# Head sums and rotation partners of the local projections as float32r products of two parts

## Chip, cores and metric

One core of a Trainium2 chip runs the whole kernel. The metric is device time of one launch in microseconds, the median of three runs. The profile is one more execution of the same program, taken by the hardware profiler.

## What is computed

One inference step of a two-layer trunk on 512 prompt tokens and 8 x 4 sample tokens (544 token columns). Each layer projects the normed input once and feeds three branches, which are gated, projected and merged. The change lies in branch C, in what happens to its queries and keys right after the projection:

```
def rms_norm(x, w):
    xf = x.astype(jnp.float32)
    return xf * lax.rsqrt(jnp.mean(xf * xf, axis=-1, keepdims=True) + NORM_EPS) * w.astype(jnp.float32)

def rope(x, pos):
    ...
    x1, x2 = x[..., :half], x[..., half:]
    return jnp.concatenate([x1 * cos - x2 * sin, x2 * cos + x1 * sin], axis=-1)
...
    cq, ck, cv = [u.reshape(b, t_len, C_GROUPS, C_HEADS, HEAD_DIM) for u in jnp.split(c_qkv, 3, axis=-1)]
    cq = rope(rms_norm(cq, lp['c_qnorm']), pos)
    ck = rope(rms_norm(ck, lp['c_knorm']), pos)
```

Heads have 64 channels; there are 3 groups of 6 heads.

## The kernel before

The kernel runs the two layers in a loop and each layer in stages. The stage here is the first part of `stage_windows`. Its 27 units (`C_UNITS`) are tiles of 128 channels (two heads) by 544 tokens, in the order q, k, v of one pair of heads, then of the next; the 544 tokens are two halves of 272 columns.

**Projection.** `channel_tile` (L411) makes a unit with 48 float32r products: weights and input are each split in a rounded high part and a rest, and high x high, rest x high and high x rest are added up. The weights come in chunks of 512 KB through a ring; ScalarE casts each to its high part (`weights_hi`, L381), then VectorE subtracts to get the rest (`weights_lo`, L391). Both are done for unit n + 2 while n is handled, into two alternating buffers. The products go to one of two pairs of PSUM banks.

**Norm and rotation of a q or k unit n.** ScalarE copies the product, scaled by the norm's weight, to `raw` (L2137) and its square to `squ` (L2140). After tile n + 1, TensorE multiplies `squ` with `bones` (1 where two channels are of one head, L2094) and `raw` with `partner` (1 where channel differs by 32 in its head, L2098): the sums of squares of each head, and each channel's partner in the rotation. Both matrices and both inputs are fp32. VectorE makes the variance from the sums (L2176), partner times sine (L2181), adds raw times cosine (L2184), which GpSimd has made in place of `raw` (L2202), then makes the rest of the weights of two units ahead, the reciprocal (L2189) of the root that ScalarE took (L2150), and the final product (L2192, `finished`).

**Transposes.** After tile n and the sums of n - 1, TensorE turns the k unit n - 3 and the v unit n - 2 to token rows (L2110, five transposes each); ScalarE copies them out (L2158, L2159) and SP stores them.

**Order of the work.** Every engine walks the units in order through its own queue and waits on semaphores. `AUX` numbers the auxiliary products (sums, partners, transposes) in the order in which TensorE makes them; number i uses pair i % 2 of PSUM banks 4 to 7, and `aux_begin` waits until number i - 2 has been read out (`aux_taken`, raised by VectorE behind the variance and behind the sine product, by ScalarE behind the copies). Per group of q, k, v there are six: sum and partner of q, transposes of the k and v before, sum and partner of k. `raw` and `squ` have two buffers each, by n % 2. On ScalarE the copy of a k unit waits for the transposes of the v unit two before, which read its buffer; the square of a q unit waits for `finished` of the k unit two before.

Of the kernel before, what the change touches and what calls it, by code (L numbers as in the profile page):

```python
# [14 lines left out]
F32 = mybir.dt.float32  # L15
F32R = mybir.dt.float32r
I32 = mybir.dt.int32
ALU = mybir.AluOpType
# [4 lines left out]
P = 128  # L23
# [11 lines left out]
NT = SEQ + NDEC  # L35
HALF = NT // 2
# [47 lines left out]
C_UNITS = [(g, p, which) for g in range(C_GROUPS) for p in range(3) for which in range(3)]  # L84
# [1899 lines left out]
def stage_windows(nc, c, e):  # L1984
# [3 lines left out]
    ps, K = e.ps, e.K  # L1988
# [6 lines left out]
    c2 = ExitStack()  # L1995
    cos, sin = [e.sb(k, [P, NT], c=c2) for k in ROTATION]
    nw = e.sb("c_norm_w", [P, 2], c=c2)
    raw, squ = [[e.sb(f"c_{n}{i}", [P, NT], c=c2) for i in range(2)] for n in ("raw", "squared")]
    turned_k = [e.sb(f"c_k_tok{i}", [P, 5, P], c=c2) for i in range(2)]
    split = e.Split(list(range(*PLAN["proj_c"])), c2, P)  # L2000
    (const_in, raw_done, sq_done, aux_mm, var_done, root_done, cos_done, sin_done, rot_sum, finished, copied) = [e.sem("c_" + s) for s in
        ("const_in", "raw", "square", "aux_mm", "var", "root", "cos", "sin", "rot_sum", "finished", "copied")]
# [11 lines left out]
    AUX = {}  # L2014
    for n in range(len(C_UNITS) + 2):
        if 1 <= n <= len(C_UNITS) and C_UNITS[n - 1][2] < 2:
            AUX["sum", n - 1] = len(AUX)
            AUX["partner", n - 1] = len(AUX)
        for u in turns_at(n):
            AUX["turn", u] = len(AUX)  # L2020
    N_QK = [sum(which < 2 for _, _, which in C_UNITS[:n]) for n in range(len(C_UNITS) + 1)]
# [3 lines left out]
    def aux(i):  # L2025

        return ps[:, 4 + 2 * (i % 2):6 + 2 * (i % 2)]
# [23 lines left out]
    with nc.Block() as block:  # L2051
# [30 lines left out]
        @block.tensor  # L2082
        def _(pe):
            def aux_begin(kind, n):
                i = AUX[kind, n]
                if i >= 2:
                    pe.wait_ge(aux_taken[i % 2], i // 2)
                return aux(i)

            def norms_and_partners(n):  # L2090
                pe.wait_ge(sq_done, N_QK[n + 1])
                o = aux_begin("sum", n)
                for h in range(2):
                    last = pe.matmul(o[:, h, 0:HALF], K["bones"][:, :], squ[n % 2][:, h * HALF:(h + 1) * HALF], start=True, stop=True)  # L2094
                last.then_inc(aux_mm, 1)
                o = aux_begin("partner", n)
                for h in range(2):
                    last = pe.matmul(o[:, h, 0:HALF], K["partner"][:, :], raw[n % 2][:, h * HALF:(h + 1) * HALF], start=True, stop=True)  # L2098
                last.then_inc(aux_mm, 1)

            def turn(n):
                _, _, which = C_UNITS[n]
                if which == 1:
                    pe.wait_ge(finished, N_QK[n + 1])
                else:
                    pe.wait_ge(raw_done, n + 1)
                src = destination(n) if which == 1 else raw[n % 2]
                o = aux_begin("turn", n)
                for i, (t0, m) in enumerate(TOK_TILES):
                    last = pe.transpose(o[0:m, i // 4, i % 4 * P:(i % 4 + 1) * P], src[:, t0:t0 + m], e.ident[:, :])  # L2110
                last.then_inc(aux_mm, 1)

            for n in range(len(C_UNITS) + 2):
                if n < len(C_UNITS):
                    split.channel_tile(pe, split.chunks[n], 0)
                if 1 <= n <= len(C_UNITS) and C_UNITS[n - 1][2] < 2:
                    norms_and_partners(n - 1)
                for u in turns_at(n):
                    turn(u)

        @block.scalar
        def _(a):
            split.weights_hi(a, 0)
            split.weights_hi(a, 1)
            a.wait_ge(const_in, 16 * 6)
            for n in range(len(C_UNITS) + 2):
                if n < len(C_UNITS):
                    which = C_UNITS[n][2]
                    o = e.unit_wait(a)[:, :, 0:HALF]
                    if n >= 2:  # L2130
                        if C_UNITS[n - 2][2] < 2:
                            a.wait_ge(aux_mm, AUX["partner", n - 2] + 1)
                            a.wait_ge(rot_sum, N_QK[n - 1])
                        else:
                            a.wait_ge(aux_mm, AUX["turn", n - 2] + 1)
                    if which < 2:
                        a.activation(halves(raw[n % 2][:, :]), o, ACT.Identity, scale=nw[:, which:which + 1]).then_inc(raw_done, 1)  # L2137
                        if n >= 2 and C_UNITS[n - 2][2] < 2:
                            a.wait_ge(finished, N_QK[n - 1])
                        a.activation(halves(squ[n % 2][:, :]), o, ACT.Square).then_inc(sq_done, 1)  # L2140
                        a.wait_ge(sq_done, N_QK[n + 1])
                    else:
                        a.copy(halves(raw[n % 2][:, :]), o).then_inc(raw_done, 1)
                        a.wait_ge(raw_done, n + 1)
                    a.sem_inc(e.taken(), 1)
                    split.weights_hi(a, n + 2)
                if 1 <= n <= len(C_UNITS) and C_UNITS[n - 1][2] < 2:
                    r = squ[(n - 1) % 2]
                    a.wait_ge(var_done, N_QK[n])
                    a.activation(r[:, :], r[:, :], ACT.Sqrt).then_inc(root_done, 1)  # L2150
                for u in turns_at(n):
                    rows, cols = token_rows(u)
                    i = AUX["turn", u]
                    k = N_K[u]
                    a.wait_ge(aux_mm, i + 1)
                    if C_UNITS[u][2] == 1 and k >= 2:
                        a.wait_ge(k_stored[k % 2], 16 * (1 + DEC_BATCH) * (k // 2))
                    a.copy(rows[:, 0:4, cols], aux(i)[:, 0, :].rearrange("p (i t) -> p i t", i=4))  # L2158
                    a.copy(rows[0:NDEC, 4, cols], aux(i)[0:NDEC, 1, 0:P]).then_inc(copied, 1)  # L2159
                    a.wait_ge(copied, N_KV[u + 1])  # L2160
                    a.sem_inc(aux_taken[i % 2], 1)

        @block.vector
        def _(v):
            split.weights_lo(v, 0)
            split.weights_lo(v, 1)
            v.wait_ge(const_in, 16 * 6)
            for n in range(len(C_UNITS) + 1):
                u = n - 1
                rotated = n and C_UNITS[u][2] < 2  # L2170
                if rotated:
                    q = N_QK[u + 1]
                    x, r, d = raw[u % 2], squ[u % 2], destination(u)
                    i = AUX["sum", u]
                    v.wait_ge(aux_mm, i + 1)
                    v.tensor_scalar(halves(r[:, :]), aux(i)[:, :, 0:HALF], 1.0 / HD, NORM_EPS, ALU.mult, ALU.add).then_inc(var_done, 1)  # L2176
                    v.wait_ge(var_done, q)
                    v.sem_inc(aux_taken[i % 2], 1)
                    i = AUX["partner", u]
                    v.wait_ge(aux_mm, i + 1)  # L2180
                    v.tensor_tensor(halves(d), aux(i)[:, :, 0:HALF], halves(sin[:, :]), ALU.mult).then_inc(aux_taken[i % 2], 1)  # L2181
                    v.wait_ge(aux_taken[i % 2], i // 2 + 1)
                    v.wait_ge(cos_done, q)
                    v.tensor_tensor(d, d, x[:, :], ALU.add).then_inc(rot_sum, 1)  # L2184
                if n < len(C_UNITS):
                    split.weights_lo(v, n + 2)
                if rotated:
                    v.wait_ge(root_done, q)
                    v.reciprocal(r[:, :], r[:, :]).then_inc(sin_done, 1)  # L2189
                    v.wait_ge(sin_done, q)  # L2190
                    v.wait_ge(rot_sum, q)
                    v.scalar_tensor_tensor(d, d, QK_SCALE if C_UNITS[u][2] == 0 else 1.0, r[:, :], ALU.mult, ALU.mult).then_inc(finished, 1)  # L2192
            v.wait_ge(finished, N_QK[-1])

        @block.gpsimd
        def _(g):
            g.wait_ge(const_in, 16 * 6)
            for n in range(len(C_UNITS)):
                if C_UNITS[n][2] < 2:
                    x = raw[n % 2]  # L2200
                    g.wait_ge(aux_mm, AUX["partner", n] + 1)
                    g.tensor_tensor(x[:, :], x[:, :], cos[:, :], ALU.mult).then_inc(cos_done, 1)  # L2202
    c2.close()

# [3 lines left out]
    c2 = ExitStack()  # L2208
# [174 lines left out]
    c2 = ExitStack()  # L2383
# [440 lines left out]
```

## Time and profile before

| | |
|---|---|
| median of 3 runs | 2824.67 us (2823.83 to 2824.96) |
| profiled execution | 2825.71 us |
| its span, first to last instruction | 2824.1 us |
| TensorE matmuls busy | 2502.8 us, 89% |
| VectorE busy | 1257.9 us, 45% |
| ScalarE busy | 913.9 us, 32% |
| GpSimd busy | 185.8 us, 7% |

PE is TensorE (PEld its weight loads), DVE VectorE, ACT ScalarE, POOL GpSimd; PEclk is the granted TensorE clock as a share of its high level. Matmuls overlap, and their ends are modelled, so a single one's duration is longer than the distance to the next. An fp32 product is recorded as two matmuls. The stage runs twice, once a layer: the first time from about 706 to 926 us of the span, the second from about 2113 to 2334.

### The profile page before, as it was taken

To read this page: it belongs to the slowest core of one execution; us is meant where nothing else is said; L and a number is where in the kernel's file an instruction comes from. 1 tells how busy PE (TensorE), PEld (TensorE's weight loads), DVE (VectorE), ACT (ScalarE), POOL (GpSimd) and SP (SyncE) were. 2 spreads that over 40 slices of the span, in tenths; PEclk is the share of its full clock that TensorE was granted. 3 is DMA by queue.
4 is the path that set the end of the run, shared out by engine and by line. 5 is a ranking of instruction groups with operands and counts; after the bars stand their busy time and mean duration, and the time that the engine had idled before them with its cause. 6 is when DMAs were issued, how large, how long until landed. Compare 5 with 4: busy or idle time off the path is not lost. (4 is left out here: it accounts for less than half of the span.)

```text
span 2824.1 us, 57983 instructions
## 1 busy us (share of the span) xinstructions
PE 2502.8 (89%) x24330; PEld 2239.7 (79%) x24330; DVE 1257.9 (45%) x1932; ACT 913.9 (32%) x1404; POOL 185.8 (7%) x276
## 2 busy tenths in 40 slices
PE   3978989898999689999959789898989996899998
PEld 3868879675999477999958689796759985769998
DVE  4554443343666543333344644423436665433333
ACT  1432012444333443322124320124443334432221
POOL 0012110110011000000000121101101110000000
PEclk9989779999999899999979897799999998999999
DMA  4200613248223159565232006122482230686561
GB/s 142 75 17 4 218 47 101 77 124 295 71 81 91 34 129 261 187 220 200 83 120 62 18 4 221 56 91 74 146 273 79 84 95 19 156 234 224 190 229 63
DMA packets 267506, 345.53 MB, mean 122 GB/s; under 512 B 32116, under 2 KB 225878, under 8 KB 265656
## 3 DMA queue, kind: packets, MB, share of 16 engines
q1 hardware_dynamic: 245384, 328.13, 36.8%
q10 hardware_dynamic: 21856, 13.63, 1.8%
q8 instruction: 194, 3.18, 0.5%
q14 instruction: 72, 0.59, 0.1%
HBM read 322.65 MB, written 102.68 MB: 151 GB/s over the span
## 5 line engine op out<-in xcount | busy, mean ns | idle before, releaser
L411 PE MATMUL ps<-x_hi,w_hi 128*128 128x272 f32 x2304 | 685.8, 298 | 47.3 <-DVE w_lo L391 40.6
L411 PE MATMUL ps<-x_hi,w_lo 128*128 128x272 f32 x2304 | 676.7, 294 | 0.0
L411 PE MATMUL ps<-x_lo,w_hi 128*128 128x272 f32 x2304 | 675.5, 293 | 0.0
L411 PEld LDWEIGHTS ps<-x_hi,w_hi 128*128 128x128 f32 x2304 | 446.4, 194 | 59.0 <-issue 36.6
L391 DVE TENSOR_TENSOR w_lo<-ring,w_hi 128x1024 fp32r<-128x1024 f32 (+4 forms) x194 | 254.5, 1327 | 466.4 <-ACT w_hi L381 445.2
L411 PEld LDWEIGHTS ps<-x_lo,w_hi 128*128 128x128 f32 x2304 | 446.5, 194 | 0.9
L411 PEld LDWEIGHTS ps<-x_hi,w_lo 128*128 128x128 f32 x2304 | 445.6, 193 | 0.0
L381 ACT CAST w_hi<-ring 128x1024 fp32r<-128x1024 f32 (+4 forms) x194 | 214.1, 1126 | 174.1 <-PE ps L447 62.6
L460 PE MATMUL ps<-w_hi,x_hi 128*128 128x256 f32 (+1 forms) x480 | 137.0, 286 | 13.7 <-DVE x_lo L2777 13.7
L460 PE MATMUL ps<-w_hi,x_lo 128*128 128x256 f32 (+1 forms) x480 | 137.4, 286 | 0.0
L460 PE MATMUL ps<-w_lo,x_hi 128*128 128x256 f32 (+1 forms) x480 | 136.4, 284 | 0.0
L2189 DVE RECIPROCAL c_squared<-c_squared 128x544 f32<-128x544 f32 x36 | 127.7, 3547 | 3.1 <-ACT c_squared L2150 3.1
L999 POOL TENSOR_TENSOR inv_lm<-inv_lt,levels 128x256 f32<-128x256 f32 (+1 forms) x82 | 59.7, 754 | 980.9 <-DVE inv_lt L1054 909.4
L428 PE MATMUL ps<-x_hi,w_hi 128*128 128x272 f32 x352 | 108.9, 309 | 7.6 <-DVE w_lo L391 3.9
L2725 ACT ACTIVATE gate<-ps 128x544 f32<-128x544 f32 x48 | 30.0, 625 | 244.3 <-PE ps L411 244.2
L428 PE MATMUL ps<-x_hi,w_lo 128*128 128x272 f32 x352 | 102.0, 290 | 0.0
L428 PE MATMUL ps<-x_lo,w_hi 128*128 128x272 f32 x352 | 101.9, 289 | 0.0
L447 PE MATMUL ps<-y_hi,w_hi 128*128 128x272 f32 x352 | 101.3, 288 | 0.0
L447 PE MATMUL ps<-y_hi,w_lo 128*128 128x272 f32 x352 | 101.2, 287 | 0.0
L447 PE MATMUL ps<-y_lo,w_hi 128*128 128x272 f32 x352 | 100.9, 287 | 0.0
L460 PEld LDWEIGHTS ps<-w_hi,x_hi 128*128 128x128 f32 (+1 forms) x480 | 85.1, 177 | 14.6 <-DVE w_lo L391 14.1
L2202 POOL TENSOR_TENSOR c_raw<-c_raw,rot_cos 128x544 f32<-128x544 f32 x36 | 48.7, 1352 | 597.6 <-PE ps L2098 597.6
(383 smaller groups left out, 4583.4 us busy)
## 6 DMA issues: line engine op xcount, KB each, us to landing
ring<-in_w_in_dram SPq DMA_DIRECT2D x44, 1024.0 KB, 5.4
ring<-in_w_in_dram SPq DMA_DIRECT2D x62, 512.0 KB, 4.2
c_rows<-in_cache_c_kv_dram SPq DMA_DIRECT2D x40, 768.0 KB, 13.7
out_c_kv_sample_dram<-in_cache_c_kv_dram SPq DMA_DIRECT2D x16, 1524.0 KB, 17.0
pages_early<-in_cache_b_k_dram SPq DMA_DIRECT2D x80, 256.0 KB, 3.8
pages_early<-in_cache_b_v_dram SPq DMA_DIRECT2D x80, 256.0 KB, 5.7
c_rows<-in_cache_c_kv_dram SPq DMA_DIRECT2D x32, 384.0 KB, 10.1
pages_more<-in_cache_b_k_dram SPq DMA_DIRECT2D x32, 256.0 KB, 3.8
```

The source lines that it names most:

```text
L381: a.copy(self.w[0][:, i % 2, k, 0:w], weights(a, n)[:, k, 0:w]).then_inc(self.w_hi, 1)
L391: v.tensor_tensor(self.w[1][:, i % 2, k, 0:w], weights(v, n)[:, k, 0:w], hi, ALU.subtract).then_inc(self.w_lo, 1)
L411: last = pe.matmul(o[:, half, 0:HALF], self.w[w][:, i % 2, k, c * P:(c + 1) * P], self.x[x][:, k, half * HALF:(half + 1) * HALF], start=(k ...
L428: last = pe.matmul(ps[:, half, 0:HALF], self.w[w][:, i % 2, k, c * P:(c + 1) * P], self.x[x][:, k, half * HALF:(half + 1) * HALF], start=( ...
L447: last = pe.matmul(o[:, half, 0:HALF], self.w[w][:, i % 2, k, c * P:(c + 1) * P], y[x][:, k0 + k, half * HALF:(half + 1) * HALF], start=(k ...
L460: last = pe.matmul(o[0:m, 0, 0:CHUNKS[n][2]], self.x[x][:, k, t0:t0 + m], self.w[w][:, i % 2, k, 0:CHUNKS[n][2]], start=(k == 0 and j == 0 ...
L999: g.tensor_tensor(lm[0:m, :].rearrange("p (i t) -> p i t", t=c), lt[0:m, :].rearrange("p (i t) -> p i t", t=c), mk, ALU.mult).then_inc(poo ...
L2189: v.reciprocal(r[:, :], r[:, :]).then_inc(sin_done, 1)
L2202: g.tensor_tensor(x[:, :], x[:, :], cos[:, :], ALU.mult).then_inc(cos_done, 1)
L2725: a.activation(halves(gate[:, u % 2]), e.pair(u)[:, :, 0:HALF], func).then_inc(e.products_taken[u % 2], 1)
```

## The change

The two fp32 products of a q or k unit become float32r products. `raw` and `squ` are each split in a rounded high part (a cast on ScalarE) and a rest (a subtraction on GpSimd), in one buffer each; `bones` and `partner`, whose entries are 0 and 1, are cast once a layer. TensorE adds up the products of both parts in PSUM. The partner is now made ahead of the sum, on TensorE and in the numbering `AUX`. The casts stand on ScalarE ahead of the release of the tile's PSUM pair and of the cast of weights. The subtractions stand on GpSimd ahead of the cosine product, which now waits for them instead of the partner product. The one buffer of the parts is written again only after the last sum that read it.

```
     for n in range(len(C_UNITS) + 2):
         if 1 <= n <= len(C_UNITS) and C_UNITS[n - 1][2] < 2:
+            AUX["partner", n - 1] = len(AUX)
             AUX["sum", n - 1] = len(AUX)
-            AUX["partner", n - 1] = len(AUX)
...
             def norms_and_partners(n):
-                pe.wait_ge(sq_done, N_QK[n + 1])
+                pe.wait_ge(const_hi, 2)
+                pe.wait_ge(raw_lo, N_QK[n + 1])
+                o = aux_begin("partner", n)
+                for h in range(2):
+                    for k in range(2):
+                        last = pe.matmul(o[:, h, 0:HALF], partner_r[:, :], raw_parts[k][:, h * HALF:(h + 1) * HALF], start=(k == 0), stop=(k == 1))
+                last.then_inc(aux_mm, 1)
+                pe.wait_ge(squ_lo, N_QK[n + 1])
                 o = aux_begin("sum", n)
                 for h in range(2):
-                    last = pe.matmul(o[:, h, 0:HALF], K["bones"][:, :], squ[n % 2][:, h * HALF:(h + 1) * HALF], start=True, stop=True)
-                last.then_inc(aux_mm, 1)
-                o = aux_begin("partner", n)
-                for h in range(2):
-                    last = pe.matmul(o[:, h, 0:HALF], K["partner"][:, :], raw[n % 2][:, h * HALF:(h + 1) * HALF], start=True, stop=True)
+                    for k in range(2):
+                        last = pe.matmul(o[:, h, 0:HALF], bones_r[:, :], squ_parts[k][:, h * HALF:(h + 1) * HALF], start=(k == 0), stop=(k == 1))
                 last.then_inc(aux_mm, 1)
...
             split.weights_hi(a, 1)
+            a.copy(bones_r[:, :], K["bones"][:, :]).then_inc(const_hi, 1)
+            a.copy(partner_r[:, :], K["partner"][:, :]).then_inc(const_hi, 1)
...
                         if C_UNITS[n - 2][2] < 2:
-                            a.wait_ge(aux_mm, AUX["partner", n - 2] + 1)
+                            a.wait_ge(aux_mm, AUX["sum", n - 2] + 1)
...
                         a.activation(halves(squ[n % 2][:, :]), o, ACT.Square).then_inc(sq_done, 1)
+                        if N_QK[n]:
+                            a.wait_ge(aux_mm, max(AUX["sum", m] for m in range(n) if C_UNITS[m][2] < 2) + 1)
+                        a.wait_ge(raw_done, n + 1)
+                        a.copy(raw_parts[0][:, :], raw[n % 2][:, :]).then_inc(raw_hi, 1)
                         a.wait_ge(sq_done, N_QK[n + 1])
+                        a.copy(squ_parts[0][:, :], squ[n % 2][:, :]).then_inc(squ_hi, 1)
...
                     v.wait_ge(aux_mm, i + 1)
+                    v.wait_ge(squ_lo, q)
                     v.tensor_scalar(halves(r[:, :]), aux(i)[:, :, 0:HALF], 1.0 / HD, NORM_EPS, ALU.mult, ALU.add).then_inc(var_done, 1)
...
-                    g.wait_ge(aux_mm, AUX["partner", n] + 1)
+                    q = N_QK[n + 1]
+                    if q > 1:
+                        g.wait_ge(aux_mm, max(AUX["sum", m] for m in range(n) if C_UNITS[m][2] < 2) + 1)
+                    g.wait_ge(raw_hi, q)
+                    g.tensor_tensor(raw_parts[1][:, :], x[:, :], raw_parts[0][:, :].bitcast(F32), ALU.subtract).then_inc(raw_lo, 1)
+                    g.wait_ge(squ_hi, q)
+                    g.tensor_tensor(squ_parts[1][:, :], squ[n % 2][:, :], squ_parts[0][:, :].bitcast(F32), ALU.subtract).then_inc(squ_lo, 1)
+                    g.wait_ge(raw_lo, q)
                     g.tensor_tensor(x[:, :], x[:, :], cos[:, :], ALU.mult).then_inc(cos_done, 1)
```

## Rows read from the trace of the kernel before

**Rows 1.** The page: busy us, share of the span, instructions of each engine.

```profile
PE 2502.8 (89%) x24330; PEld 2239.7 (79%) x24330; DVE 1257.9 (45%) x1932; ACT 913.9 (32%) x1404; POOL 185.8 (7%) x276
```

**Rows 2.** Busy time by stretches (us, instructions), granted clock, share of DMA, GB/s.

```profile
core 0: us, PE busy (x) PEld busy (x) DVE busy (x) ACT busy (x) POOL busy (x), PEclk, DMA share, GB/s
805.00:835.00 30.00, 29.83 (x225) 28.61 (x224) 20.82 (x16) 11.28 (x17) 2.70 (x2) 1.00 0.32 90
```

**Rows 3.** Timeline of VectorE (start, us, operation): variances, the last product of layer 1.

```profile
722.34 0.72 DVE L2176 TENSOR_SCALAR c_squared<-ps 128x544 f32<-128x544 f32 x1 [2.72 <-PE ps L2094]
...
744.10 0.72 DVE L2176 TENSOR_SCALAR c_squared<-ps 128x544 f32<-128x544 f32 x1 [2.18 <-PE ps L2094]
...
907.95 0.72 DVE L2176 TENSOR_SCALAR c_squared<-ps 128x544 f32<-128x544 f32 x1 [1.99 <-PE ps L2094]
...
924.08 0.73 DVE L2192 SCALAR_TENSOR_TENSOR ck<-ck,c_squared 128x544 f32<-128x544 f32 x1
```

**Rows 4.** Timeline of TensorE, 789 to 800 us, products of tiles left out.

```profile
789.80 1.08 PE L2094 MATMUL ps<-c_squared,bones 128*128 128x272 f32 x4
790.71 1.08 PE L2098 MATMUL ps<-c_raw,partner 128*128 128x272 f32 x4
791.84 0.73 PE L2110 MATMUL ps<-ident,ck 128*128 128x128 f32 x5
...
799.19 0.29 PE L411 MATMUL ps<-x_hi,w_lo 128*128 128x272 f32 x1
799.31 1.08 PE L2094 MATMUL ps<-c_squared,bones 128*128 128x272 f32 x4
```

**Rows 5.** Timeline of VectorE in the same group.

```profile
790.91 0.72 DVE L2176 TENSOR_SCALAR c_squared<-ps 128x544 f32<-128x544 f32 x1 [1.99 <-PE ps L2094]
791.83 0.72 DVE L2181 TENSOR_TENSOR cq<-ps,rot_sin 128x544 f32<-128x544 f32 x1 [0.19 <-PE ps L2098]
...
796.07 1.23 DVE L391 TENSOR_TENSOR w_lo<-ring,w_hi 128x1024 fp32r<-128x1024 f32 x1 [1.67 <-ACT w_hi L381]
797.21 3.55 DVE L2189 RECIPROCAL c_squared<-c_squared 128x544 f32<-128x544 f32 x1
...
803.70 1.22 DVE L391 TENSOR_TENSOR w_lo<-ring,w_hi 128x1024 fp32r<-128x1024 f32 x1
```

**Rows 6.** Timeline of ScalarE: k's two copies, weights' cast, square of the next q.

```profile
793.53 0.71 ACT L2137 ACTIVATE c_raw<-ps,c_norm_w 128x544 f32<-128x544 f32 x1 [5.92 <-PE ps L2110]
794.15 0.61 ACT L2140 ACTIVATE c_squared<-ps 128x544 f32<-128x544 f32 x1
794.93 1.05 ACT L381 CAST w_hi<-ring 128x1024 fp32r<-128x1024 f32 x1 [0.17 <-ACT c_squared L2140]
...
809.18 0.62 ACT L2140 ACTIVATE c_squared<-ps 128x544 f32<-128x544 f32 x1 [1.08 <-DVE ck L2192]
```

**Rows 7.** Groups by shape, whole span: count, busy us, mean ns, idle before.

```profile
L2202 POOL TENSOR_TENSOR c_raw<-c_raw,rot_cos 128x544 f32<-128x544 f32 x36 | 48.7, 1352 | 597.6 <-PE ps L2098 597.6
L1560 POOL TENSOR_SCALAR yb<-yb,prm 128x544 f32<-128x544 f32 x8 | 18.5, 2326 | 79.7 <-POOLq L232 79.7
...
L2740 ACT CAST x_hi<-merged 128x544 fp32r<-128x544 f32 x16 | 8.9, 640 | 0.0
```

**Rows 8.** Timeline of VectorE and GpSimd in another stage, 192 to 198 us.

```profile
192.46 0.42 DVE L1066 TENSOR_TENSOR inv_xt<-ident,inv_xt 128x256 f32<-128x256 f32 x1
...
196.22 0.94 POOL L999 TENSOR_TENSOR inv_lm<-inv_lt,levels 128x256 f32<-128x256 f32 x1
...
196.61 0.83 DVE L1065 TENSOR_TENSOR inv_x<-ident,inv_x 128x256 f32<-128x256 f32 x1
197.37 0.94 DVE L1066 TENSOR_TENSOR inv_xt<-ident,inv_xt 128x256 f32<-128x256 f32 x1
```

**Rows 9.** Busy time by stretches in the stages behind this one.

```profile
950.00:960.00 10.00, 7.25 (x74) 5.41 (x70) 6.74 (x36) 4.96 (x14) 0.00 (x0) 1.00 0.01 2
...
1030.00:1040.00 10.00, 7.26 (x55) 6.83 (x55) 6.01 (x13) 3.58 (x6) 0.00 (x0) 0.94 1.11 219
```

**Rows 10.** Timeline of TensorE at the stage's end, clock at its low level.

```profile
924.87 1.33 PE L2110 MATMUL ps<-ident,ck 128*128 128x128 f32 x5 [6.53 <-DVE ck L2192]
```

More of the change, by code:

```diff
@@ L1999, in stage_windows @@
     turned_k = [e.sb(f"c_k_tok{i}", [P, 5, P], c=c2) for i in range(2)]
+    raw_parts, squ_parts = [[e.sb(f"c_{n}_{k}", [P, NT], F32R, c=c2) for k in ("hi", "lo")] for n in ("raw", "square")]
+    bones_r, partner_r = [e.sb(n, [P, P], F32R, c=c2) for n in ("bones_r", "partner_r")]
+    raw_hi, squ_hi, raw_lo, squ_lo, const_hi = [e.sem("c_" + s) for s in ("raw_hi", "square_hi", "raw_lo", "square_lo", "const_hi")]
     split = e.Split(list(range(*PLAN["proj_c"])), c2, P)
```

## Prediction

> **What bounds the kernel now.** I read the page's shares first: TensorE's matmuls are busy 89% of the span, VectorE 45%, ScalarE 32%, GpSimd 7% [rows 1]. That is a mean over stages, so the local projections are read by themselves. A table by stretches shows this stage solid: TensorE busy 29.83 of 30 us, clock granted 1.00, VectorE 20.82, GpSimd 2.70 [rows 2]. A cut in TensorE's work here is therefore worth its full size, as long as nothing else is nearly as long. To see how near the others are I laid the timelines of one group (units q, k, v) side by side. I call the start of the sums' product of a q unit s. A group takes 23.41 us: seven of them lie between the variances at 744.10 and 907.95 [rows 3].
>
> TensorE: sums at 789.80, partners at 790.71, transposes at 791.84, tile v up to 799.31, then the sums of k [rows 4]. VectorE: variance at 790.91, sine product at 791.83, and from the rest of the weights at 796.07 an unbroken row of work [rows 5] that ends where ScalarE, which waited for it, squares the next q at 809.18 [rows 6]. That is a loop: sums of q, transposes, ScalarE's scaled copy of k at 793.53, its cast of weights at 794.93, VectorE's rest of them at 796.07, two reciprocals, square of the next q, its sums. From sums to square it takes 809.18 - 789.80 = 19.38 us; with the square's own 0.62 us it leaves 3.4 of the 23.41 us free. The change shortens TensorE's side and puts its new work into this loop.
>
> **The change part by part.**
>
> *TensorE's products.* An fp32 product of two halves takes 790.71 - 789.80 = 0.91 us, both kinds 1.83. Each becomes four float32r products, which follow each other at 0.12 to 0.125 us [rows 4]: 0.50 a kind, 1.00 both. Saved: 0.83 a unit, 1.66 a group, so TensorE alone would need 21.75 us. Over 18 groups that is 30 us, the most that the change could give.
>
> *Two ScalarE casts of 128x544 a unit.* The same cast elsewhere takes 0.64 us [rows 7]. Back to back, starts lie a duration less 0.09 apart (the 0.71 us copy is followed after 0.62 [rows 6]), so 0.55 each. They stand ahead of the weights' cast: from the copy of k to that cast it is 1.40 now and becomes 0.62 + 0.61 + 2 x 0.55 = 2.33. The two casts of constants at the stage's start lie in ScalarE's wait for the first tile and cost nothing; without this cover, about 0.5 us a layer (an estimate, below the 0.64 us of the wider cast).
>
> *Two GpSimd subtractions a unit, ahead of the cosine product.* No float32r result of GpSimd is in the trace. The nearest row is its fp32 product of the same size, 1.35 us; the bounds are 0.64 (ScalarE's cast of that size) and 2.33 (GpSimd with one tensor and a scalar, a mean that holds waits) [rows 7]. I take 1.35, the same engine with two tensors of the same size, and 1.31 between starts. The copy's rest starts 0.74 after its cast (0.64 and 0.1 for the signal, which from ScalarE to VectorE is 0.09: 794.93 + 1.05 to 796.07). So from the next q's square to its sums it takes 0.61 + 0.74 + 1.31 + 1.35 + 0.1 = 4.1 us, where now the square alone is waited for.
>
> *Order of partner and sum.* The auxiliary products go in turn through two pairs of PSUM banks. The transposes of k now take the pair that the variance empties, VectorE's first step, and start 0.2 us behind it: 790.91 + 0.72 to 791.84 [rows 4, 5]. With partner and sum swapped they get the partners' pair, which the sine product empties, VectorE's second step. The variance can start 0.70 after s (0.37 to the last product, its 0.29, 0.04 of signal), the sine product 0.87 later, lasting 0.72. The transposes then start at s + 2.35 instead of 0.72, and tile v is queued behind them on TensorE.
>
> *VectorE against GpSimd.* Elsewhere a 128x256 VectorE operation on two SBUF tensors takes 0.42 us, but 0.83 and 0.94 beside a GpSimd operation on two tensors, and that one grew to 0.94 as well; the first blocked one ended 0.28 us after the GpSimd operation, and the next GpSimd operation did not get ahead of it [rows 8]. The Trainium skill (SBUF — State Buffer, "Who interferes with whom") says that these two kinds of instruction exclude each other for a whole instruction, whichever began first. That speaks against this change: by the rule it comes to the 2867 us below, without it to the 2843 of the first rival. The trace agrees with the rule.
> GpSimd has one operation a unit now and gets three in a row, and the weights' rest falls into them. If the copy's cast starts at r, the second subtraction runs from r + 0.74 + 1.31 = r + 2.05 to r + 3.40, and the weights' rest is due at r + 1.10 + 1.14 = r + 2.24. It can run only at 3.40 + 0.28 - 0.42 = r + 3.26, so it is 1.02 late; in the k unit that lies on the loop. In the q unit the v weights' rest, due just ahead of the variance, is held too: it runs from s - 0.24, and 1.14 later, at s + 0.90, the variance. If VectorE gets in first by those 0.2 us, the q unit's subtraction loses the time instead, and the loop is as long within 0.1.
>
> *The loop, added up.* Variance s + 0.90, sine product 1.77 to 2.49, transposes 2.55; copy of k 1.69 later as now (793.53 - 791.84), 4.24; weights' cast 6.57; weights' rest due 7.71, runs 8.73; next square 13.11 later as now (809.18 - 796.07), 21.84; next sums 25.95. TensorE itself would be there sooner: transposes and tile v 7.47 us (799.31 - 791.84), k's products 1.00, two tiles of 6.03 ((23.41 - 9.51 - 1.83)/2; 9.51 is 789.80 to 799.31), the second of them held for its weights until 8.73 + 7.63 + 1.23 = 17.6 (7.63 is 803.70 - 796.07): ready at 23.6. It idles 1.0 us for the copy's rest, 0.8 for the square's, 2.0 for the transposes' pair and 0.5 for weights.
>
> *The clock.* TensorE would have over 4 us of gaps in 26. Elsewhere the granted clock was 1.00 in a stretch where it was busy 7.25 of 10 us, and 0.94 in one of 7.26 [rows 9], so both can come. At the low level five transposes take 1.33 us instead of 0.73 [rows 4, 10]: the two sets on the loop up to some 0.8 more, while tiles at half pace hide first in TensorE's lead of 1 us. Between 0 and 0.8 I take the middle, 0.4: 26.35 us a group.
>
> *The sum.* In the first group there are no transposes. Tile k ends at 721.22 (722.34 [rows 3] less 1.12, the distance of 790.91 from 789.80); its casts start 1.4 later, the second subtraction at about 725.2, behind the rotation's addition; the weights' rest gets in at 726.3, and 13.11 + 4.1 later, at 743.5, come the next sums, against 742.98: +0.5. Seven groups: 7 x (26.35 - 23.41) = +20.6. From the last sums the same steps, without weights, end at s + 18.1 against 18.0 now (906.83 to 924.81): +0.1. Together +21.2 a layer, +42.4 for two. The profiled execution took 2825.71 us (span 2824.1 and 1.6 around it), 1.04 above the median of the runs, which goes from 2824.67 to 2867.
>
> **The rivals.**
>
> *No contention on the loop* (20%): subtractions short enough, or signals such that the weights' rest goes first in k and last in q. Variance at 0.70, transposes 2.35, no 1.02: the loop is 24.7, 1.3 above now, +18 us, 2843 without clock loss. For it: the order hangs on 0.2 us. Against: it must fall right in both units.
>
> *The clock falls in every group and stays low* (11%): TensorE loses more than its lead, another 1 to 1.5 us a group, 2881 to 2888. For it: the gaps lie close together. Against: the stretch with 1.00.
>
> *TensorE remains the bound* (6%), the other side. It decides if the loop is under 21.75 us, that is if the 4.1 us from square to sums were about nothing, or if that square did not gate the next sums. Then 1.66 a group is kept: 2824.67 - 30 = 2795. For it: 3.4 us are free now. Against: 1.66 of them go with the faster products, and the chain of subtractions is longer than the rest.
>
> *The transposes start as early as now* (8%), because the pair is not what held them. Then the loop is 24.1 with contention, 23.1 without: 2832 or 2817, about where it is now. For it: 0.2 us is also what a change of operation could take. Against: the start follows the variance.
>
> **How the numbers follow.** My forecast holds 55%; alone it goes from 2857 (no clock loss, subtractions of 1.2) to 2880 (0.8 for the clock, subtractions of 1.6). Down to 2838 and up to 2888 it takes in the cases without contention and of the low clock, and leaves out less than 2 in 10. From no change 0.2%, 5.6 us, can be told. Faster 8% (TensorE the bound, part of the last rival), within 5%, slower 87%.
>
> **What would show it.** Right: 0.5 us for each kind of product; 25 to 27 us from variance to variance of the q units; TensorE waiting for both GpSimd subtractions of each q, and for the sine product ahead of the transposes of k; TensorE 24 to 26 of 30 us busy; some 128x1024 rests of weights at over 2 us instead of 1.23. Wrong: groups of 21.8 us with TensorE solid, subtractions well under 1 us, or transposes right behind the sums.

## The result, and the profile after

The changed kernel takes 2868.77 us (median of 4 runs, 2865.66 to 2872.20) beside 2824.25 us for the kernel before (4 runs, 2821.83 to 2824.96): ratio 1.0158, interval 1.0144 to 1.0171. It is slower by 44.5 us; 2867 had been forecast.

Where the time went is read from the stage itself. From the first variance of q to the start of the last product of k it takes 201.74 us of layer 1 before [rows 3]; after, the same rows stand at 724.37 and 948.16, which is 223.79. Layer 2 grew by 21.66 as well, so both together by 43.7 us, which is the whole difference within what the runs scatter.

The page after (busy us, share of the span, instructions), to be held against [rows 1], and a table by stretches cut at the variances of the q units, one group a row, against [rows 2]:

```profile
PE 2504.8 (87%) x24330; PEld 2248.1 (78%) x24330; DVE 1294.4 (45%) x1932; ACT 949.9 (33%) x1480; POOL 315.4 (11%) x348
```

```profile
core 0: us, PE busy (x) PEld busy (x) DVE busy (x) ACT busy (x) POOL busy (x), PEclk, DMA share, GB/s
...
798.58:825.28 26.70, 24.41 (x170) 23.87 (x170) 18.30 (x14) 10.85 (x18) 9.91 (x7) 0.87 0.23 65
...
878.30:903.94 25.64, 22.13 (x170) 21.29 (x170) 18.33 (x14) 10.85 (x18) 9.94 (x7) 1.00 0.31 86
```

Before, the stretch was solid and a group took 23.41. Now a group takes 25.61 to 26.73 us. In layer 1 it is 25.64 where the granted clock stayed at 1.00, and up to 26.7 where it was 0.87 to 0.94. VectorE and ScalarE are far from full, so no engine sets the pace; a chain through them does.

TensorE in the group from 798.58 on, its products of tiles left out, then what it waited for from 705 to 950 us (us in total, times, longest):

```profile
796.37 0.36 PE L2099 MATMUL ps<-c_raw_hi,partner_r 128*128 128x272 f32 x1
...
797.63 0.39 PE L2105 MATMUL ps<-c_square_hi,bones_r 128*128 128x272 f32 x1 [0.53 <-POOL c_square_lo L2222]
...
800.31 1.30 PE L2117 MATMUL ps<-ident,ck 128*128 128x128 f32 x5 [1.90 <-DVE cq L2196]
```

```profile
PE ps L2117 <- DVE cq L2196: 15.3, 8, 1.9
PE ps L2117 <- DVE ck L2207: 6.7, 1, 6.7
PE ps L2105 <- POOL c_square_lo L2222: 4.0, 8, 0.5
PE ps L2099 <- issue: 3.7, 6, 0.7
```

The transposes (L2117), which began 0.2 us behind the variance [rows 4, 5], now wait 1.9 us for the sine product L2196 (eight times in this layer), and the sums wait 0.5 for GpSimd's second subtraction. The wait for ck is the layer's end and was there before.

VectorE, GpSimd and ScalarE in the same group, against [rows 5, 6]:

```profile
798.58 0.71 DVE L2191 TENSOR_SCALAR c_squared<-ps 128x544 f32<-128x544 f32 x1
799.44 0.72 DVE L2196 TENSOR_TENSOR cq<-ps,rot_sin 128x544 f32<-128x544 f32 x1
...
806.11 2.31 DVE L391 TENSOR_TENSOR w_lo<-ring,w_hi 128x1024 fp32r<-128x1024 f32 x1 [5.19 <-ACT w_hi L381]
808.35 3.54 DVE L2204 RECIPROCAL c_squared<-c_squared 128x544 f32<-128x544 f32 x1
...
823.05 2.31 DVE L391 TENSOR_TENSOR w_lo<-ring,w_hi 128x1024 fp32r<-128x1024 f32 x1 [2.77 <-ACT w_hi L381]
825.28 0.71 DVE L2191 TENSOR_SCALAR c_squared<-ps 128x544 f32<-128x544 f32 x1
```

```profile
804.67 1.35 POOL L2220 TENSOR_TENSOR c_raw_lo<-c_raw,c_raw_hi 128x544 fp32r<-128x544 f32 x1 [4.83 <-ACT c_raw_hi L2153]
805.99 1.35 POOL L2222 TENSOR_TENSOR c_square_lo<-c_squared,c_square_hi 128x544 fp32r<-128x544 f32 x1
807.31 2.34 POOL L2224 TENSOR_TENSOR c_raw<-c_raw,rot_cos 128x544 f32<-128x544 f32 x1
```

```profile
793.59 0.63 ACT L2149 ACTIVATE c_squared<-ps 128x544 f32<-128x544 f32 x1 [2.39 <-DVE ck L2207]
...
802.77 0.72 ACT L2146 ACTIVATE c_raw<-ps,c_norm_w 128x544 f32<-128x544 f32 x1 [6.52 <-PE ps L2117]
...
804.97 1.06 ACT L381 CAST w_hi<-ring 128x1024 fp32r<-128x1024 f32 x1
...
820.31 0.63 ACT L2149 ACTIVATE c_squared<-ps 128x544 f32<-128x544 f32 x1 [2.12 <-DVE ck L2207]
```

A blocked instruction shows as a longer one, not as a later one: the rest of the weights takes 2.31 us instead of 1.23, and it ends 1.08 us behind the subtraction that began at 805.99. The cosine product behind that subtraction is blocked in turn (2.34 for 1.35). The loop closes: ScalarE's square at 820.31 waited for VectorE's last product of k. Its links, from sums to sums, are 2.68 to the transposes, 2.46 to the copy of k, 2.20 to the weights' cast, 1.14 to their rest, 2.24 to the reciprocal, 11.96 to the square, and about 4.0 to the next sums (793.59 to 797.63): 26.7 us.

How much VectorE was blocked in all is one row of the groups by shape: 86 rests of weights, mean 1653 ns, where it was 1223 before; 37.0 us more.

```profile
L391 DVE TENSOR_TENSOR w_lo<-ring,w_hi 128x1024 fp32r<-128x1024 f32 x86 | 142.2, 1653 | 138.6 <-ACT w_hi L381 138.5
```

### The profile page after: what moved, and what is told of

It reads as the page before. It is cut to its first block and busy times, and to the rows that moved or that the text cites. A ratio compares the mean times of both kernels' runs of the same rounds, so it can differ in the third digit from the quotient of the medians.

```text
span 2867.0 us, 58271 instructions
## 1 busy us (share of the span) xinstructions
PE 2504.8 (87%) x24330; PEld 2248.1 (78%) x24330; DVE 1294.4 (45%) x1932; ACT 949.9 (33%) x1480; POOL 315.4 (11%) x348
## 5 line engine op out<-in xcount | busy, mean ns | idle before, releaser
L391 DVE TENSOR_TENSOR w_lo<-ring,w_hi 128x1024 fp32r<-128x1024 f32 (+4 forms) x194 | 291.4, 1517 | 519.9 <-ACT w_hi L381 498.5
L411 PEld LDWEIGHTS ps<-x_hi,w_hi 128*128 128x128 f32 x2304 | 452.5, 196 | 61.2 <-issue 36.6
L2220 POOL TENSOR_TENSOR c_raw_lo<-c_raw,c_raw_hi 128x544 fp32r<-128x544 f32 x36 | 49.1, 1363 | 506.8 <-ACT c_raw_hi L2153 506.8
```

Of the source, the lines that this page charges most:

```text
L391: v.tensor_tensor(self.w[1][:, i % 2, k, 0:w], weights(v, n)[:, k, 0:w], hi, ALU.subtract).then_inc(self.w_lo, 1)
L411: last = pe.matmul(o[:, half, 0:HALF], self.w[w][:, i % 2, k, c * P:(c + 1) * P], self.x[x][:, k, half * HALF:(half + 1) * HALF], start=(k ...
L2220: g.tensor_tensor(raw_parts[1][:, :], x[:, :], raw_parts[0][:, :].bitcast(F32), ALU.subtract).then_inc(raw_lo, 1)
```

## The experiments

Each kernel's ratio is against the kernel before, timed beside it. "Group" is the mean distance of two variances of q, over seven distances in each layer; "stages" is the sum over both layers of the time from the first variance of q to the last product of k. Both are from the profiled run. What a profiled run spends outside the stages goes from 2411.6 us (e5) to 2426.9 (e11), so a total can move by some us that the stages do not show, and the group is the firmer measure. The edits are shown shortened.

| kernel | us | ratio (95%) | group | stages |
|---|---|---|---|---|
| before | 2824.25 | 1 | 23.41 | 403.5 |
| changed | 2868.77 | 1.0158 (1.0144 to 1.0171) | 26.30 | 447.2 |
| e1 sine product first | 2844.08 | 1.0082 (1.0056 to 1.0107) | 25.13 | 426.0 |
| e2 weights of k's units first | 2838.87 | 1.0053 (1.0031 to 1.0076) | 24.50 | 420.0 |
| e3 a buffer for each square | 2827.17 | 1.0012 (1.0002 to 1.0022) | 23.87 | 407.0 |
| e4 subtractions of k held | 2851.59 | 1.0098 (1.0076 to 1.0121) | 25.30 | 431.5 |
| e5 high parts only | 2821.71 | 0.9995 (0.9983 to 1.0007) | 23.78 | 408.4 |
| e6 = e1 + e2 + e3 | 2800.61 | 0.9916 (0.9901 to 0.9931) | 22.11 | 379.7 |
| e7 before, pair swapped | 2847.39 | 1.0078 (1.0060 to 1.0096) | 24.83 | 424.7 |
| e8 before, parts made, unused | 2853.17 | 1.0103 (1.0088 to 1.0119) | 25.12 | 432.3 |
| e9 before, casts alone | 2830.30 | 1.0018 (1.0004 to 1.0032) | 23.94 | 411.0 |
| e10 = e1 + e3 | 2814.96 | 0.9954 (0.9930 to 0.9978) | 22.77 | 388.3 |
| e11 = e1 + e2 | 2824.29 | 0.9994 (0.9984 to 1.0004) | 23.40 | 401.4 |

The theory is the prediction's loop, with three links that the change made longer: the pair of banks that holds back the transposes, the casts and blocked rests of weights in k's unit, the chain from a square to its sums. Its rivals are that TensorE at a lower clock is the bound, and that the added operations cost their own length wherever they stand.

**e1.** On VectorE the sine product goes ahead of the variance, so the pair that the transposes take is emptied first.

```diff
-  variance <- aux("sum");  sine product <- aux("partner")
+  sine product <- aux("partner");  variance <- aux("sum")
```

> VectorE makes the sine product ahead of the variance, so the PSUM pair that the transposes of k wait for is empty one VectorE step earlier. Loop theory (sums of q, pair emptied, transposes, copy of k, weights' cast and rest, next square, casts and subtractions, next sums): the transposes start about 1.8 us instead of 2.7 after the sums, 0.86 less a group, 7 groups and 2 layers: about -12 us, 2857. Rival, TensorE still sets the pace and is slowed only by its clock: no change, 2869. Rival, the subtractions of GpSimd alone cost it: no change.

The wait of the transposes fell from 1.9 to 1.0 us and the group by 1.17 us, 24.85 where the clock was at 1.00 (0.79 less than 25.64 for a link 0.86 shorter). The rest is clock, which fell in fewer groups, and the last group, 2.9 us shorter in each layer (0.6 of it only because its variance now stands behind the sine product). The direction and the link are the theory's; the size came out twice the 12 us expected. The stages hold 21.2 of the 24.7 us; where the others went is open.

**e2.** In k's units ScalarE casts the weights ahead of the two casts of parts.

```diff
+  if which == 1: a.wait_ge(sq_done, ...); a.sem_inc(e.taken(), 1); split.weights_hi(a, n + 2)
   a.copy(raw_parts[0], raw[n % 2]);  a.copy(squ_parts[0], squ[n % 2])
```

> In k units ScalarE casts the weights before it casts the two parts. Loop theory: the weights' cast comes 1.1 us earlier, and VectorE's rest of these weights meets no GpSimd subtraction any more (1.23 us instead of 2.3); then the root, which stands behind the two casts, holds the reciprocal, so of 2.2 us a group 1.4 is kept: about -20 us, 2849. If the long rest of weights has another cause than the subtractions, it stays at 2.3 us and 0.8 a group is kept: -11 us, 2858. TensorE as the bound: no change, 2869.

The rest of weights in k's unit is at 1.23 us again, while that of v's stays at 2.32, and the group is 1.80 us shorter: 24.2 where the clock was at 1.00, 1.44 less than 25.64, which is the 1.4 expected. In all it took off 29.9 us where 20 had been expected; the stages hold 27.2 of them. Timeline of VectorE in this kernel, the last rest of v's weights and the next of k's unit:

```profile
817.95 2.32 DVE L391 TENSOR_TENSOR w_lo<-ring,w_hi 128x1024 fp32r<-128x1024 f32 x1 [2.78 <-ACT w_hi L381]
825.84 1.23 DVE L391 TENSOR_TENSOR w_lo<-ring,w_hi 128x1024 fp32r<-128x1024 f32 x1 [3.30 <-ACT w_hi L381]
```

**e3.** Squares of q and of k have a buffer each (the two buffers there were, given out by kind instead of in turn), so the square of the next q waits for the product of the q before, not for that of k.

```diff
-  a.wait_ge(finished, N_QK[n - 1]);  a.activation(squ[n % 2], ..., ACT.Square)
+  a.wait_ge(finished, N_QK[n - 2]);  a.activation(squ[which], ..., ACT.Square)
```

> The squares of q units and of k units have a buffer each (the same two buffers, taken by kind instead of by parity), so the square of the next q does not wait for the k unit's final product. Loop theory: this cuts the loop; the next square, casts and subtractions come some 2 to 3 us earlier, and a group falls from 26.3 to about 24.2, bound by the weights for the second tile and by TensorE with its wait for the pair: about -30 us (2832 to 2842). Rival, TensorE with its lower clock sets the pace: no change, 2869. Rival, the subtractions are a cost by their own length: no change.

This opens the loop at its closing link, and alone takes 41.6 of the 44.5 us back, more than the 30 expected. A group is 23.8 us with the clock at 1.00, and all that TensorE still waits for is the pair and a rest of weights (two rows of what it waited for from 745 to 925 us):

```profile
PE ps L2117 <- DVE cq L2196: 12.5, 7, 1.8
PE ps L411 <- DVE w_lo L391: 2.5, 6, 0.4
```

So 23.8 less 1.8 and 0.4 is 21.6: TensorE is the bound, plus those two waits. A low clock as the bound is thereby out: with the same products the granted clock is 0.96 to 1.00 in five stretches of 30 us from 745 on, and in the changed kernel itself a group at 1.00 still took 25.64.

**e4.** GpSimd's subtractions of k wait until the rest of the weights is made; the subtractions themselves are all there.

```diff
+  if C_UNITS[n][2] == 1 and n + 2 < len(C_UNITS): g.wait_ge(split.w_lo, split.ready(n + 2))
   g.wait_ge(raw_hi, q);  g.tensor_tensor(raw_parts[1], ...)
```

> GpSimd's subtractions of a k unit wait until VectorE has made the rest of the weights two units ahead; nothing else moves. Contention as the cause of the long rest: it falls from 2.3 to 1.23 us in k units, the loop is 1.1 shorter, and the subtractions still end about when the k sums need them: -13 to -15 us, 2854 to 2856. If the rest is long for another reason: it stays at 2.3 us, and the time is 2869 or some us more, because the subtractions of k come 2 to 3 us later.

The rest in k's unit is at 1.23 us again, and the group is 1.00 us shorter in the mean. At a clock of 1.00 it is 25.03, only 0.61 less than 25.64. From the rest to the reciprocal it takes 1.14 us now instead of 2.24 to 2.27, so the block lay on the loop with its 1.1 us. But the subtractions, now later, push the cosine product back onto VectorE's last product of q, which takes about 1.2 us instead of 0.73, and 0.49 comes back; the other 0.4 of the 1.00 is clock. VectorE in one group:

```profile
826.91 1.23 DVE L391 TENSOR_TENSOR w_lo<-ring,w_hi 128x1024 fp32r<-128x1024 f32 x1 [4.11 <-ACT w_hi L381]
828.05 3.54 DVE L2204 RECIPROCAL c_squared<-c_squared 128x544 f32<-128x544 f32 x1
831.63 1.22 DVE L2207 SCALAR_TENSOR_TENSOR cq<-cq,c_squared 128x544 f32<-128x544 f32 x1
```

**e5.** High parts alone: no subtractions, one product a half and kind.

```diff
-  for k in range(2): last = pe.matmul(o, partner_r, raw_parts[k], ...)
+  last = pe.matmul(o, partner_r, raw_parts[0], ...)
-  g.tensor_tensor(raw_parts[1], ...);  g.tensor_tensor(squ_parts[1], ...)
```

> The changed kernel with the high parts alone: GpSimd's two subtractions and the two products with a rest per kind are left out (so the rests are missing from the sums and the partners); both casts of ScalarE, the swapped order of the pair and everything else stay. Loop theory: from the square to the sums the 4.0 us become 1.8 (the second cast's end), so 2.2 us less, and the rest of k's weights, no longer blocked behind GpSimd, gives 1.1 back; but with the square so early the rest of v's weights stands ahead of the variance, and the transposes come later by about 1.2: a group of about 24.0 us for the 26.3 of the changed kernel, in all about 2837 us. Rival, that the subtractions cost what they themselves take and block: 2 times 1.35 and 1.1 fewer per group and kind, a group at or under 22.9 us, in all 2822 or less. Rival, that the change's cost lies in the casts and the pair's order alone: about as now, 2860 or more.

The total fits the rival, the group does not: 23.45 in most distances, against 24.0 for the loop and 22.9 or less for the rival. This profiled run spent less outside the stages than any other, so the group decides, and it lies between the two. Held against the changed kernel at the same clock it is 25.64 - 23.45 = 2.2 us, where the loop gives 2.1 (2.2 and 1.1 less, 1.2 more). The 24.0 had been taken from the mean with its share of low clock (26.3 less 2.1 is in fact 24.2). TensorE has now less to do than in any other kernel here and waits longest, up to 3.0 us, for the sine product.

**e7 and e8** put one half of the change each into the kernel before.

```diff
 e7
-  AUX["sum"], AUX["partner"];  sums, then partners (float32)
+  AUX["partner"], AUX["sum"];  partners, then sums (float32)
 e8
+  a.copy(raw_parts[0], ...);  a.copy(squ_parts[0], ...)    # ahead of weights_hi
+  g.tensor_tensor(raw_parts[1], ...);  g.tensor_tensor(squ_parts[1], ...)
+  v.wait_ge(squ_lo, q)                                      # variance
```

> The kernel before, with the partner product ahead of the head sums, both in float32 as before, no parts. Pair theory: the transposes then wait for the sine product, which comes behind the variance, instead of for the variance alone, so TensorE, which had no wait in a group there, gets one of about 1.7 us in each of the 18 groups of a pair: a group of 25.0 us for 23.4, in all about 2849. Rival, that TensorE's queue is not touched by the order, the sine product being done by then: no change, 2824.

> The kernel before, with both casts and both subtractions made at the same places as in the changed kernel, the variance waiting for the last of them, but TensorE's products left in float32 and unaware of them. Loop theory: in the kernel before TensorE was busy throughout and the loop over VectorE, ScalarE and GpSimd had over 3 us to spare in a group; the casts (0.9 us) and the blocked rest of weights (1.1) fit into that: no change, 2824, at most some 0.2 us a group. Rival, that casts, subtractions and their contention for VectorE cost time by themselves wherever they stand: 1 us or more a group, 2838 and up.

e7 bears out the pair: TensorE, without a wait in a group before, now has this one each time and no other, and the group is 1.42 us longer at a clock of 1.00 (24.83 for the 25.0 expected). It is less than the wait because v's transposes follow k's sooner, as told below.

```profile
824.01 0.74 PE L2110 MATMUL ps<-ident,ck 128*128 128x128 f32 x5 [1.78 <-DVE cq L2181]
```

e8 went against what I expected of it: 25.0 us in most groups instead of no change. That is within the number of its rival, by which casts, subtractions and blocks cost time wherever they stand. VectorE and TensorE in that kernel (its variance is L2184, its transposes L2112):

```profile
819.79 2.23 DVE L391 TENSOR_TENSOR w_lo<-ring,w_hi 128x1024 fp32r<-128x1024 f32 x1 [2.77 <-ACT w_hi L381]
821.95 0.71 DVE L2184 TENSOR_SCALAR c_squared<-ps 128x544 f32<-128x544 f32 x1
```

```profile
822.86 0.74 PE L2112 MATMUL ps<-ident,ck 128*128 128x128 f32 x5 [1.66 <-DVEq L2186]
```

The rest of v's weights, 2.23 us long, stands ahead of the variance, and the transposes wait for that. So the loop closes through ScalarE's weights' cast behind the square, even though the sums wait for no subtraction. What it had to spare in the kernel before is the 1.99 us that the variance waited for TensorE [rows 5], not 3.4; and it grew by 0.8 for the casts and 1.0 for the block, each in both units, 3.6 in all. 23.41 - 1.99 + 3.6 = 25.0. This sum was made after the result; e9 tries it. Against the rival stand e3 and e6, where all casts, subtractions and blocked rests are there (the rests' means are 1670 and 1461 ns) and a group is no more than TensorE's own 21.6 to 21.7 us and its waits.

**e9** takes the subtractions out of e8 again.

> The kernel before with the two casts of ScalarE alone, no subtractions, TensorE's products in float32 and unaware of them. In the kernel before, the variance of q could have started 2.0 us earlier if TensorE's sums had been there: that is what the loop over ScalarE and VectorE had to spare. With casts and subtractions the loop grew by 0.8 twice for the casts (square to weights in q's half, copy to weights in k's) and by 1.0 twice for the rests of the weights blocked behind GpSimd, 3.6 in all, and came out at 25.0 us a group. Theory that the blocking counts as much as the casts: 1.6 alone stay under the 2.0, so no change, 23.4 us a group, 2823. Rival, that GpSimd's blocking only fills time that VectorE would have waited anyway and the casts do it all: 25.0 us a group, 2850.

23.96 in most groups, between the 23.4 and the 25.0, so both were missed. The rests of weights are not blocked here (group mean 1223 ns, as before), but another instruction is. VectorE's work now comes later against TensorE's, so that k's cosine product on GpSimd starts 0.14 us ahead of VectorE's last product of q and holds it (in the kernel before it starts 0.6 us behind, at 801.39 against 800.79). That product is 0.72 us long when alone. The group by shape, then a usual group and the one exception of layer 1:

```profile
L2202 DVE SCALAR_TENSOR_TENSOR cq<-cq,c_squared 128x544 f32<-128x544 f32 x18 | 27.0, 1501 | 0.6
```

```profile
848.55 1.35 POOL L2213 TENSOR_TENSOR c_raw<-c_raw,rot_cos 128x544 f32<-128x544 f32 x1 [8.18 <-PE ps L2100]
848.69 1.79 DVE L2202 SCALAR_TENSOR_TENSOR cq<-cq,c_squared 128x544 f32<-128x544 f32 x1
```

```profile
825.29 0.72 DVE L2202 SCALAR_TENSOR_TENSOR cq<-cq,c_squared 128x544 f32<-128x544 f32 x1
825.45 1.78 POOL L2213 TENSOR_TENSOR c_raw<-c_raw,rot_cos 128x544 f32<-128x544 f32 x1 [9.04 <-PE ps L2100]
```

With this block of 1.07 the casts' loop, 23.41 - 1.99 + 1.6 = 23.0, becomes 24.1 (measured 23.96). In the exception VectorE's product came first and GpSimd's was held instead; there the distance is 23.35, TensorE's own. So the casts fit into the slack, and it is contention that carries them over it; that the slack is 2.0 us rests on these sums and on this one group.

**e10, e11 and e6** join the repairs.

> The changed kernel with the sine product ahead and a buffer each for the squares, without the earlier cast of k's weights. If TensorE is the bound once the buffers are apart: 23.8 us of the version with the buffers alone less the 0.9 of the sine product, 22.9 a group, in all about 2811. If the third repair is needed as well to keep the loop under TensorE's work: 23.4 or more, 2820 or more. If the third repair gave nothing: 22.1, 2801.

> The changed kernel with the sine product ahead and the weights of k's units cast first, the squares' buffers shared as they were. If both repairs shorten the same loop, what they took one at a time adds up: 26.3 less 1.2 less 1.8, 23.3 us a group, in all about 2819 to 2823. If each of them alone already bared another bound, the two together give less than the sum: 24.0 us a group or more, 2831 or more.

> The changed kernel with the three repairs together: VectorE takes the sine product ahead of the variance, ScalarE casts the next weights ahead of the parts in k's units, and the squares of q and of k have a buffer each. Loop theory: with the squares' buffers apart the loop over VectorE and ScalarE no longer sets the pace; TensorE does, which in that version alone still waited 1.9 us for the sine product and 0.5 for a rest of weights in a group of 23.8. The sine product ahead takes 0.9 of it and the cast ahead up to 0.5: a group of 22.4 to 23.0 us for 23.4 before the change, the first group 1.5 us shorter, in all 2807 to 2816, so faster than the kernel before. Rival, that what is taken from TensorE comes back as waits for VectorE, GpSimd or ScalarE whichever way they are ordered: at or above 23.4 us a group, 2822 to 2830.

e11 adds up: 1.17 and 1.80 off 26.30 make 23.33, measured 23.40 (at a clock of 1.00, 25.64 less 0.79 less 1.44 is 23.41), so both act on one loop; it is level with the kernel before. e10 comes to 22.77, where 22.9 had been expected with TensorE as the bound. e6 is 22.11 in every group, 24 us of both stages less than before, and beats both kernels at 0.9916. Its stretch is solid again, and one wait of 0.4 us a group is left:

```profile
775.00:805.00 30.00, 29.59 (x234) 28.93 (x233) 25.88 (x20) 13.85 (x23) 11.35 (x8) 1.00 0.29 80
```

```profile
811.44 0.74 PE L2117 MATMUL ps<-ident,ck 128*128 128x128 f32 x5 [0.41 <-DVE cq L2195]
```

22.11 less 0.41 is 21.70 us, what TensorE alone needs; 21.75 had been worked out. Blocked instructions are still there (the rests' mean is 1461 ns); they no longer lie on what sets the pace. It came out below the 2807 us expected: the pair's wait fell to 0.4, where 0.9 less than 1.9 had been reckoned, and the wait for a rest of weights went altogether.

## Why the prediction was right

*The products* became as cheap as said: 0.50 us a kind at a clock of 1.00 (887.18 to 887.68 below), and 21.70 us of TensorE a group once nothing else held it. The other-side rival was thus priced rightly and failed on its condition: it needs the loop opened, and the change lengthened it.

*The loop.* With the clock at 1.00 it is 25.64 us (25.95 in the sum). The group from 878.30 on shows it, TensorE, then ScalarE and VectorE:

```profile
877.35 0.40 PE L2105 MATMUL ps<-c_square_hi,bones_r 128*128 128x272 f32 x1 [0.51 <-POOL c_square_lo L2222]
...
880.03 0.74 PE L2117 MATMUL ps<-ident,ck 128*128 128x128 f32 x5 [1.90 <-DVE cq L2196]
880.60 0.71 PE L2117 MATMUL ps<-ident,c_raw 128*128 128x128 f32 x5
...
887.18 0.29 PE L2099 MATMUL ps<-c_raw_hi,partner_r 128*128 128x272 f32 x1
...
887.68 0.29 PE L2105 MATMUL ps<-c_square_hi,bones_r 128*128 128x272 f32 x1
...
902.99 0.39 PE L2105 MATMUL ps<-c_square_hi,bones_r 128*128 128x272 f32 x1 [0.52 <-POOL c_square_lo L2222]
```

```profile
881.41 0.71 ACT L2146 ACTIVATE c_raw<-ps,c_norm_w 128x544 f32<-128x544 f32 x1 [5.41 <-PE ps L2117]
...
883.61 1.06 ACT L381 CAST w_hi<-ring 128x1024 fp32r<-128x1024 f32 x1
...
898.98 0.63 ACT L2149 ACTIVATE c_squared<-ps 128x544 f32<-128x544 f32 x1 [3.87 <-DVE ck L2207]
```

```profile
884.75 2.34 DVE L391 TENSOR_TENSOR w_lo<-ring,w_hi 128x1024 fp32r<-128x1024 f32 x1 [4.11 <-ACT w_hi L381]
```

By its links, where s is 877.35: the variance at s + 0.95 (0.90 in the sum), transposes 2.68 (2.55), copy of k 1.38 behind them (1.69), weights' cast 2.20 behind that (2.33), their rest 1.14 (1.14), the next square 14.23 later (14.13), square to sums 4.01 (4.1). One link was clearly off, the copy of k, taken "as now". The 1.69 held a wait that the swap removes. Before, v's transposes took the pair of the sine product and started 0.15 us behind its end, 0.86 behind k's [rows 4, 5]; now they take the variance's pair, long empty, and follow at 0.57, and at 0.58 in e7, the swap alone.

```profile
792.70 0.73 PE L2110 MATMUL ps<-ident,c_raw 128*128 128x128 f32 x5
```

Each link was undone alone, or made alone, and moved the group by about its size, at a clock of 1.00: the pair 0.79 off and, in e7, 1.42 on, so the rival in which the transposes start as early as now, 8%, fell with it; the block in k 1.1 off its link (1.02), of which 0.61 was kept; square to sums, opened, all that lies above TensorE's own pace and its two waits.

Of TensorE's idle times the pair's came out as said, 1.9 us (2.0). Those for the rests of parts were shorter, 0.5 for the square's (0.8) and at most 0.7 for the copy's (1.0; the profile calls it "issue", and it ends 0.1 us behind that rest in all six groups that have it). For weights there was 0.4 once in the seven groups, not 0.5 in each. TensorE was busy 22.13 of 25.64 us at 1.00 and 24.41 of 26.70 at 0.87, or 25.9 and 27.4 of 30, where 24 to 26 had been said.

*Contention.* The rival without it, 20%, fell. The order that hung on 0.2 us went as the sum had it: in group after group the subtraction of the square came first and the rest of weights was held, by 0.12 us in the group shown above (805.99 and 806.11). The Trainium skill (SBUF — State Buffer, "Who interferes with whom") calls the ports that VectorE and GpSimd share an exclusive lock. The trace agrees: 2.31 us for 1.23, 2.34 for 1.35, and 1.23 again in e4 with the same subtractions later.

*The clock.* It was taken at 0.4 us a group and cost 0.7 (26.30 less 25.64), so this term was too low by 0.3, and the loop, by the copy of k, too high by 0.3. That the two cancel is luck. What it does is the longer transposes (1.30 us for 0.74), which lie on the loop: in the group at 0.87 the copy of k comes 2.46 us behind them instead of 1.38, which is the whole 1.06 between 26.70 and 25.64, and all other links are the same within 0.03. It also rose again within the stage, so the rival of a clock that stays low fell too.

*Two terms were mis-sized.* The first group cost 0.23 us, not 0.5. The last cost 1.4 a layer, not 0.1: from the last variance of q to the last product of k 17.52 us against 16.13. There the copy of k came 1.3 us later behind the variance and its root another 0.9, behind the casts, and only 0.8 came back, where k's rotation no longer waits for its cosine product. With all of this the stages grew by 43.7 us, where 42.4 had been added up.

*One sentence was wrong without touching the sum.* The 3.4 us that were said to be free left out that the rest of v's weights stands ahead of the variance on VectorE; e8 and e9 speak for 2.0. The chain of the changed kernel was added up with that rest in it, which is why the forecast held.

What stays open: the clock's part was read from groups at either level, and not tried by itself.

## What to carry to other kernels

A stage in which one engine is solid can still have a loop through three others only 2 us shorter; look for it (which instruction of the next round waits for which of this one, through which buffer) before moving work off the full engine, and count the slack at the narrowest wait, with every instruction that stands ahead in each queue. Here the faster products took 1.7 us a group off TensorE, and 1.3 of them came through (23.41 to 22.11), but only after the buffers of the squares were given out anew, which opened the loop, and two reorderings. Where GpSimd gets work on two SBUF tensors, list VectorE's instructions on two SBUF tensors that it will meet, since each can cost most of the other's length (1.08 of 1.35 us here).

## What the runs showed of the hardware that was not expected

The block moves on: GpSimd's cosine product, never blocked before (mean 1352 ns), took 2279 ns in the changed kernel, because VectorE's held instruction got in between two of GpSimd's. Which side pays went by who started first, and in e9 a lead of 0.15 us decided it: VectorE's product took 1.79 us for 0.72 when it started 0.14 behind the cosine product, and the cosine product took 1.78 for 1.35 when it started 0.16 behind VectorE's. The reciprocal, which reads one tensor, kept its 3.54 us beside the cosine product (808.35 to 811.89 against 807.31 to 809.65).

The subtractions to float32r took as long as an fp32 product, 1363 and 1381 ns against 1352.

Gaps of nearly the same size left the clock alone in one kernel and not in another: e7 waited 1.78 us in each group at a granted clock of 1.00, e8 1.7 with 0.94 in two of five stretches of 30 us.
